# Two weight slices and the score products trade places around the last chain

## The diff under test

In the last chain the thirty-two slice groups take the place of the sixteen score groups as filler, and their two units are loaded between the query units and the first branch's. The score groups move behind the chain: eight after the first two units of the first branch, eight after the next two. The slices' results go to another tile (`v_own`, in rows_and_state) and are stored before the last head's results, and the three tiles that the ring gains at the end of the chain now wait for these stores too. The banks and waits are moved to suit.

```diff
@@ plan
         if j == KW - 1:
             query_part(2)
             query_part(3)
-            for i in range(KD):
-                stream.append(("score", *divmod(i, KD // 2)))
-                if i == 1:
-                    stream.append(turns.pop())
+            rest = slices()
+            stream += [next(rest), next(rest), next(rest), turns.pop()]
+            stream += rest
...
     feed(10 ** 6)
-    feed(10 ** 6)
+    heads = branch(0, 2)
+    stream += [next(heads) for _ in range(4)]
+    feed(4)
+    events.extend(("score", 0, k) for k in range(KD // 2))
+    stream += [next(heads) for _ in range(9)]
     events.append(("scores", 0))
-    heads = branch(0, 2)
-    stream += [next(heads) for _ in range(13)]
     feed(4)
+    events.extend(("score", 1, k) for k in range(KD // 2))
     events.append(("scores", 1))
-    feed(4)
     events.append(("p_turn", 0))
...
-        if m == 2:
-            stream += slices()
-            feed(10 ** 6)
@@ hybrid_step
-        slice_out = late[:, 8 * W - 512:8 * W]
+        slice_out = v_own
@@ sync
                 elif SLOT[u] > NRING + 1:
                     sp.wait_ge(S("heads_done"), KW)
                     sp.wait_ge(S("sgu_stored"), 32)
+                    sp.wait_ge(S("slices_stored"), 32)
@@ gpsimd
             pool.dma_start(v_c, A["cache_v"]).then_inc(S("cache_v_in"), 16)
+            pool.wait_ge(S("slice_out"), 3)
+            pool.dma_start(O["mem_k"], slice_out[:, 0:MEM]).then_inc(S("slices_stored"), 16)
+            pool.dma_start(O["mem_v"], slice_out[:, MEM:2 * MEM].rearrange("p (m c) -> p m c", m=2)).then_inc(S("slices_stored"), 16)
             pool.wait_ge(S("heads_done"), KW)
@@ tensor, score
-                        pe.wait_ge(S("branch_out"), r + 1)
+                        pe.wait_ge(S("slice_out"), 1 + 2 * r)
@@ tensor, slice
+                    if k == 0:
+                        pe.wait_ge(S("mem_ready"), KD)
+                        pe.wait_ge(S("own_out"), N_OWN)
+                        pe.wait_ge(S("branch_out"), 2)
+                        pe.wait_ge(S("query_w_out"), 8)
```

More of the change, by code:

```diff
@@ L100 @@
 BRANCH_BANKS, CTX_BANKS, MEM_V_BANKS = ((3, 1), (0, 1), (0, 1)), (4, 5), (6, 2)
+SLICE_BANKS = ((0,), (1, 2))
 FRAME_BANKS = [(4, 5) if j == 1 else (2, 3) for j in range(KW + 1)]
@@ L109, in cost @@
 def cost(e):
-    return {"frame": 0.9, "own": 1.75 if e[1] == T_GV else 0.88, "query_w": 0.88, "score": 0.9, "qk_turn": 0.4, "branch": 0.88}.get(e[0], 0)
+    return {"frame": 0.9, "own": 1.75 if e[1] == T_GV else 0.88, "query_w": 0.88, "score": 0.9, "slice": 0.43, "qk_turn": 0.4, "branch": 0.88}.get(e[0], 0)
 def plan():
@@ L668, in _ @@
                             .then_inc(S(f"rows_stored{m % 3}"), 16)
[L670 to L673, removed]
+            pool.wait_ge(S("stored"), 16 * 3)
+            pool.wait_ge(S("slices_stored"), 32)
             for m in range(3):
@@ L1017, in _ @@
                     _, n, k, u = e
+                    if k == 0:
[3 more added lines that the diff above has]
+                        pe.wait_ge(S("query_w_out"), 8)
                     w = weights(u)[:, 128 * k:128 * k + 128]
+                    b = [bank[i] for i in SLICE_BANKS[n]]
                     if n == 0:
-                        ins = pe.matmul(bank[4][:, 0:MEM], w, mem_t[:, k, :], start=k == 0, stop=k == KD - 1)
+                        ins = pe.matmul(b[0][:, 0:MEM], w, mem_t[:, k, :], start=k == 0, stop=k == KD - 1)
                     else:
                         for m in range(2):
-                            ins = pe.matmul(bank[5 + m][:, 0:128], mem_t[:, k, 128 * m:128 * m + 128], w, start=k == 0, stop=k == KD - 1)
+                            ins = pe.matmul(b[m][:, 0:128], mem_t[:, k, 128 * m:128 * m + 128], w, start=k == 0, stop=k == KD - 1)
                     last_of(e, u, ins)
@@ L1230, in _ @@
                     products(act, u)
+                    act.wait_ge(S("sgu_stored"), 32)
                     for m in range(n + 1):
-                        copy(slice_out[:, MEM * n + 128 * m:MEM * n + (128 * m + 128 if n else MEM)], bank[4 + n + m][:, 0:128 if n else MEM], "slice_out")
+                        copy(slice_out[:, MEM * n + 128 * m:MEM * n + (128 * m + 128 if n else MEM)], bank[SLICE_BANKS[n][m]][:, 0:128 if n else MEM], "slice_out")
                 elif kind == "scores":
```

## The computation

```python
def memory_kv(mem, g_mem, w_mem_k, w_mem_v):
    mn = rmsnorm(mem, g_mem)                       # mem: 256 rows of 2048
    k = mn @ w_mem_k; v = mn @ w_mem_v             # both are outputs too
def mem_xattn(q, mem_k, mem_v):                    # 4 heads of 256
    s = einsum('bthd,bmhd->bhtm', qh, mem_k) * 256 ** -0.5
    return einsum('bhtm,bmhd->bthd', softmax(s), mem_v)
# layer: a = rwkv7 recurrence (16 heads), b = spatial gating, c = mem_xattn
mix = sum(gates * (branch @ w_branch)) @ w_out
h = x + rmsnorm(mix);  y = h + rmsnorm(conv_ffn(rmsnorm(h)))   # w_up, conv, gelu, w_down
```

## The kernel as it stood

| | |
|---|---|
| median of 3 runs | 1091.09 us (1089.94 to 1095.09) |
| the profiled execution | 1088.76 us; span 1087.0 us |
| spans of the 8 cores | 1080.9 to 1087.0 us |
| TensorE matmul busy | 894.2 us (82%) |
| VectorE, ScalarE busy | 374.4 us (34%), 192.4 us (18%) |
| the chain that ended last | TensorE 54%, DMA 40%, VectorE 3% |
| DMA moved | 319.24 MB, mean 294 GB/s |

### Profiler output for the unedited kernel

The page is one execution under the profiler, slowest core; times in us unless marked ns, Lnnn a source line. Parts: engine busy times, 40 slices in busy tenths (PEclk is TensorE's granted clock), DMA queues, the critical chain, the costliest instruction groups (busy, mean ns, idle before and its releaser), DMA issues.

```text
span 1087.0 us, 18217 instructions; the slowest of 8 cores (1080.9 to 1087.0 us)
## 1 busy us (share of the span) xinstructions
PE 894.2 (82%) x7764; PEld 423.7 (39%) x7764; DVE 374.4 (34%) x914; ACT 192.4 (18%) x392; POOL 37.9 (3%) x76
## 2 busy tenths in 40 slices
PE   4999999899999999997999974876966666666665
PEld 3634644555546565654755421221611111111111
DVE  5643622446654465775632101111110110111013
ACT  3122202214122424233221002110000000000001
POOL 0000100000000000000000100000000000000010
PEclk9999999999989999998999997899999999999999
DMA  9999894269694969595779999999999999999996
GB/s 262 336 342 334 291 305 166 96 223 315 204 330 165 323 228 320 213 320 181 251 234 330 318 346 347 343 328 344 342 324 347 346 332 339 344 337 330 345 339 231
DMA packets 48432, 319.24 MB, mean 294 GB/s; under 512 B 6640, under 2 KB 8976, under 8 KB 11104
## 3 DMA queue, kind: packets, MB, share of 16 engines
q1 hardware_dynamic: 44448, 305.90, 83.5%
q0 software_dynamic: 3904, 12.17, 3.5%
HBM read 316.68 MB, written 1.37 MB: 293 GB/s over the span
## 4 chain that ended last, share of the span: by engine, by line
PE 54%; DMA 40%; DVE 3%; issue 1%; ACT 1%; SPq 1%; DVEq 0%; ACTq 0%
PE bank L692 19%; DMA weight_ring<-in_w_up 15%; PE bank L708 11%; DMA weight_ring<-in_w_down 10%; PE bank L895 6%; PE bank L903 5%; DMA small<-in_w_up 3%; DMA ends_and_queries<-in_w_down 3%; DMA rows_and_state<-in_w_out 3%; DMA small<-in_w_down 3%; PE bank L877 3%; DMA weight_ring<-in_w_own 2%; PE bank L700 1%; PE bank L1013 1%; PE bank L991 1%; PE bank L969 1%
## 5 line engine op out<-in xcount | busy, mean ns | idle before, releaser
L692 PE MATMUL bank<-weight_ring,x_and_work 128*64 128x512 f32 x1312 | 313.1, 607 | 79.6 <-DMA weight_ring<-in_w_up 37.1
L692 PEld LDWEIGHTS bank<-weight_ring,x_and_work 128*64 128x64 f32 x1312 | 85.1, 137 | 271.3 <-issue 156.3
L1308 DVE TENSOR_SCALAR x_and_work<-x_and_work,consts 128x16 f32<-128x16 f32 x11 | 2.6, 236 | 325.9 <-ACT x_and_work L1097 325.9
L895 PE MATMUL bank<-x_and_work,weight_ring 128*64 128x266 f32 x576 | 94.7, 407 | 18.2 <-DMA weight_ring<-in_w_frame 13.9
L1094 ACT ACTIVATE x_and_work<-bank 128x256 f32<-128x256 f32 (+3 forms) x96 | 42.5, 443 | 362.2 <-PE bank L708 154.0
L708 PEld LDWEIGHTS bank<-x_and_work 64*64 64x64 f32 x2240 | 74.8, 136 | 34.9 <-issue 31.6
L708 PE MATMUL bank<-x_and_work 64*64 64x64 f32 x2240 | 85.9, 222 | 0.0
L903 PE MATMUL bank<-x_and_work,weight_ring 128*64 128x266 f32 x512 | 81.8, 393 | 0.0
L1490 DVE STREAM_TRANSPOSE x_and_work<-x_and_work 32x160 f32<-32x160 f32 (+1 forms) x192 | 62.4, 325 | 6.6
L895 PEld LDWEIGHTS bank<-x_and_work,weight_ring 128*64 128x64 f32 x576 | 39.8, 142 | 40.8 <-issue 21.6
L1304 DVE TENSOR_TENSOR x_and_work<-x_and_work 128x320 f32<-128x320 f32 (+3 forms) x98 | 51.9, 529 | 10.8 <-ACT x_and_work L1288 7.8
(11 more groups left out here) (276 smaller groups left out, 832.5 us busy)
## 6 DMA issues: line engine op xcount, KB each, us to landing
weight_ring<-in_w_own SPq DMA_DIRECT2D x80, 1024.0 KB, 13.0
weight_ring<-in_w_up SPq DMA_DIRECT2D x49, 1024.0 KB, 33.1
weight_ring<-in_w_down SPq DMA_DIRECT2D x27, 1024.0 KB, 33.8
weight_ring<-in_w_branch SPq DMA_DIRECT2D x21, 1024.0 KB, 12.8
weight_ring<-in_w_frame SPq DMA_DIRECT2D x18, 1024.0 KB, 12.9
weight_ring<-in_w_query SPq DMA_DIRECT2D x8, 1024.0 KB, 8.1
weight_ring<-in_w_out SPq DMA_DIRECT2D x8, 1024.0 KB, 28.8
w_ranks<-in_w_up SPq DMA_DIRECT2D x7, 1024.0 KB, 33.9
```

The source lines that it names most:

```text
L692: ins = pe.matmul(out[64 * h:64 * h + 64, :], x, w[:, 512 * h:512 * h + 512], start=start, stop=stop)
L895: pe.matmul(b[0][r, 0:NF], w[:, r], x_t[:, k, 0:NF], start=k == 0, stop=k == KD - 1)
```

## On the chip

The edit cost 1.1% of the run time.

The changed kernel is slower. In the first comparison its time is 1.011 times that of the kernel before, 95% interval [1.0056, 1.0163]; timed again the ratio is 1.0073 [1.0046, 1.0100], which on 1091.09 us is 8.0 us. (Executions that a lower granted clock on some cores made clearly longer are left out of all ratios and means here, which is why the plain median of the first comparison, 1115.19 us, is not used; of the two executions behind the first ratio one, 1111.57 us, still has two cores at a clock of 0.95, so the second ratio is the firmer.) The profiled execution took 1097.24 us, the eight spans 1087.1 to 1095.4 us, in the mean 1092.5 us against 1083.7 us before.

A forecast was written before the change was run, and what follows sets the result against it. The prediction took the weight stream to bound the kernel from about 551 us; 5.6 us of stop plus 3.1 us for a late unit less 6.3 us gained gave +2.4 us on 1,091: 1,093 us, range 1,087 to 1,099.

The forecast's parts named there:

- the weight stream bounds the kernel from 551 us on: From about 551 us to the end: weight loads set the time, with DMA share 1.00 at 335 to 344 GB/s.
- TensorE itself catches up: Behind the chain: TensorE makes up the moved score work, because it waits for weights from 635 us on.
- The gain of the two units under the chain: Under the last chain: two 1,024 KB units load there, so the stream after 551 us is 6.3 us shorter.
- the one unit that the slices keep out of the ring: At the chain's end: slices hold two ring tiles, only the first is refilled; one unit less is prefetched, 3.1 us late.
- the size of the stop: At the first value product: 8.9 of 14.5 us are hidden, so the weight stream stops for 5.6 us, never regained.
- a delay of 14.5 us: Behind the chain: sixteen score groups, two in 1.99 us or less, put about 14.5 us more before the first value product.
- a unit that the slices' hold makes late: In the cover of the late release: the late unit adds 3.1 us to about 5.8 us of queue.
- The wait for the slices' stores: At the chain's end: the new wait falls mostly under 3 MB of loads that run anyway; a small store took 8.0 us.
- the strongest way to a slower time: Slices' stores land late, three tiles stay empty some 5 us more, the value-product stop comes in full: about 1,100 us.
- The forecast's figure for the queue alone: At the value products' tile release: landing 12.9 us after issue, 7.1 us with a near-empty queue; queue covers about 5.8 us.

## Looking back

### Why the prediction was wrong

The forecast was 2 us more, with a chance of 0.24 for slower by over 0.5%; the kernel became 0.7% slower (8.0 us) by the repeated timing, 1.1% by the first. Main cause: the sixteen score groups, moved behind the last chain, make the first value product (the next to free a ring tile after the first branch's products) start at 600.03 us instead of 582.02 us; the ring of weight tiles is then full and untouched for too long, the weight stream runs dry between 590 and 630 us, and since everything behind is bound by that stream, what it loses is lost to the end. With seven eighths of the moved products left out the kernel takes 0.9986 times the time before. With the same products merely repeated behind the chain of the old kernel it takes 1.0149 times. With as many extra products some 50 us later, where many loads are still on their way, it takes 0.9985 times.

Point by point:

- That the weight stream bounds the kernel from 551 us on, and that TensorE itself catches up, was right: 14.08 us of added TensorE work ahead of the output projection left the DMA share at 0.98 to 1.02 and the time unchanged. The Trainium skill, "Perfetto Trace Analysis", section "Optimization Strategy", takes a repeated gap on the engine that should be saturated as a sign that buffers may be short; here there are two gaps, not a repeating one, and the trace agrees as to the cause, as both open where the queue waits for a tile.
- The gain of the two units under the chain, forecast as 6.3 us, less 3.1 us for the one unit that the slices keep out of the ring, was right as a difference: with the stores' wait gone and few score products left the kernel is 0.27% faster, 2.9 us, where 3.2 us were forecast. The two terms were not measured apart. The DMA share under the chain was read from one core whose chain ended late, 0.08 from 540 to 550 us; the mean of the eight cores is 0.44.
- The step that failed is the size of the stop: 8.9 us of a delay of 14.5 us were to be hidden by the loads already queued and by a unit that the slices' hold makes late, and the stream was to stop for 5.6 us. It was empty for 11.3 us in the mean of the eight cores; on the core shown it was 10.3 us, 7.3 us of them at the late release (1.3 + 5.6 + 0.4) and 3.0 us ahead of it. With the stores' wait taken out, so that the late release acts alone, the first value product came 17.9 us later in the mean and the stream was empty for 10.0 us, so 7.9 us were hidden. Of the 4.4 us that this is above the forecast, 3.4 us are thus the delay taken too short and 1.0 us the cover taken too large; the stores' wait adds the other 1.3 us.
- Why the delay was longer: the two score blocks themselves take 7.17 us each, as forecast, but the first value product came 18.0 us later on the cores shown. What was missed are waits: 2.84 us idle before the first branch product, which now comes straight behind the chain and needs the last head (before, other scores ran there and 0.50 us was idle), and 1.28 us before the softmax is turned, as the second block now stands directly ahead of it.
- The wait for the slices' stores was to fall mostly under loads that run anyway, and their landing late was named as the strongest way to a slower time. They did land late, after up to 11.0 us: the three tiles were issued at 567.00 instead of 555.88 us, and the stream was 30% empty from 560 to 570 us. The Trainium skill, "Trainium Kernel Development and Optimization", section "Key Constraints", says that DMAs issued from the SyncE, ScalarE and GpSimd queues run on the same 16 engines and interleave; the trace agrees: the second store lands 0.7 us behind a 1,024 KB load issued 7.3 us ahead of it, and in the run with more weights in flight beside it, it took 16.6 us. Yet this gap is not the main cause. Alone, with few score products left, it emptied the stream for 3.3 us; taking the wait out of the changed kernel gave only 1.3 us of stream back, as the rest was lost at the ring's release.

With the measured terms, 11.3 us of empty stream less the gain of 2.9 us, the sum is 8.4 us, beside the 8.0 us of the repeated timing. The form of the sum held; its term for the empty stream was half of what was measured.

### What to carry to other kernels

When a weight stream bounds what follows, as here, a piece of compute without weights should stand where many loads are still on their way (the last ones landed 32.3 us after their issue), not where the ring is full and waits for a consumer; the same 14 us cost 16 us at one place and nothing some 50 us later. The cover of a stall is the queue ahead of the late unit, and the delay to hold against it is that of the first product that frees a tile, with all waits on its way counted, not just the moved work. Two stops of the same stream need not add up: removing the earlier one, 3.3 us by itself, gave 1.3 us while the later one stood. And a gap is better read from all cores than from one, as their chains do not end together.

### What was not expected

- Repeating the scores in the old kernel cost 16 us by the timing where 6 to 8 us were expected from a queue cover of 7 to 8 us. The first value product was 16.4 us later in the mean, and the stream was empty for 13.0 us: the cover was 3.4 us. The forecast's figure for the queue alone, 5.8 us (12.9 less 7.1 us to landing), was the one to apply, as the slices make no unit late in this run. Part of the rest may be that the stream also restarts slowly: the shares were 0.29 and then 0.76 in the two stretches around the first value products, which free a tile every 4.2 us (594.17, 598.35 and 602.58 us) while the stream takes one in about 3.1 us.
- A store of 128 KB took 11.0 us, and 16.6 us with more weights in flight, though units of 1,024 KB landed in 7.1 us (kernel before) and 5.6 us (after) where little was queued ahead of them: a wait on a small store in the middle of this full stream was a wait for the stream.
